# Moving GpSimd's result operations, the decay scan and the first loads in an eight-core decoder trunk

### What is the reference?

```python
# x (8, 2048, 1024) f32; two layers, each a token mixer and a squared-ReLU MLP
for i in range(2):
    mod = silu(c) @ ada_w[i] + ada_b[i]
    shift_t, scale_t, gate_t, shift_c, scale_c, gate_c = split(mod, 6)
    h = rmsnorm(x, norm_g[i, 0]) * (1.0 + scale_t) + shift_t
    y = gla_mixer(h, ...) if i == 0 else diff_mixer(h, cos, sin, ...)
    x = x + gate_t * y
    h = rmsnorm(x, norm_g[i, 1]) * (1.0 + scale_c) + shift_c
    x = x + gate_c * (square(relu(h @ mlp_w1[i])) @ mlp_w2[i])
return rmsnorm(x, final_g)

# gla_mixer, 4 heads, in chunks:
#   b = cumsum(log_sigmoid(a_lr @ w_a2 + b_a) / 16)     # the decay scan
#   q_dec = q * exp(b); k_intra = k * exp(-b)
#   o = mask(q_dec k_intra^T) v + q_dec state           # the chunk mask
#   y = (rmsnorm(o) * silu(r + b_r)) @ w_o
# diff_mixer, 8 heads, causal:
#   q, k = rope_partial(q), rope_partial(k)             # the rotation's sum
#   o = softmax(q1 k1^T) v - lam * softmax(q2 k2^T) v   # the result operations
#   y = (rmsnorm(o) * (1 - lambda_init)) @ w_o
```

### Which lines change?

The eight squares of the norm's first two pieces get eight buffers in place of two. GpSimd issues the second half of weight block 0 after the first x piece has landed, and block 2 after the whole of block 1; SyncE issues the second x piece after the first half of block 2. The decay scan becomes a tile of its own ("zs"), which stands behind a chunk's "CC". GpSimd's result operations ("E2") leave the tiles behind the last value step and go into the next slot, behind "R".

```diff
@@ start_tiles
-    out += [("a", 0), ("z", 0, 0)]
-    fill = [("v", 0, 0), ("v", 0, 1), ("ze", 0, 0), ("z", 0, 1), ("v", 0, 2), ("q", 0, 0), ("k", 0, 0), ("v", 0, 3),
+    out += [("a", 0), ("z", 0, 0), ("zs", 0, 0)]
+    fill = [("v", 0, 0), ("v", 0, 1), ("ze", 0, 0), ("z", 0, 1), ("zs", 0, 1), ("v", 0, 2), ("q", 0, 0), ("k", 0, 0), ("v", 0, 3),
             ("ze", 0, 1), ("q", 0, 1), ("k", 0, 1)]
@@ gla_tiles
+            zs = [[("zs", n, 0)], [("zs", n, 1)]]
...
+            zs = [[], []]
...
-        mid = early + [("CC", s, 1), ("OI", s, 0), f[0]] + z0 + [("CC", s, 2), ("OI", s, 1), f[1],
+        mid = early + [("CC", s, 1)] + zs[0] + [("OI", s, 0), f[0]] + z0 + [("CC", s, 2)] + zs[1] + [("OI", s, 1), f[1],
@@ att_tiles
             end = (h * PER_HEAD + STEPS.index((J, J))) // 2 + 1
+            put(end + 1, "E2", h, J)
             put(end + 1, "E3", h, J)
...
-    order = {"R": 0, "O": 1, "V": 2, "G": 4, "E4": 5, "E6": 6, "E3": 7, "E5": 8}
+    order = {"R": 0, "E2": 0.5, "O": 1, "V": 2, "G": 4, "E4": 5, "E6": 6, "E3": 7, "E5": 8}
...
-            tiles += av_tiles(av[0]) + items + av_tiles(av[1])
+            tiles += [e for e in items if e[0] == "E2"] + av_tiles(av[0])
+            tiles += [e for e in items if e[0] != "E2"] + av_tiles(av[1])
@@ av_tiles
-    return [("AV", st)] + ([("E1", h, J), ("E2", h, J)] if m == J else [])
+    return [("AV", st)] + ([("E1", h, J)] if m == J else [])
@@ two_squares
-    return nrm == 0 or (nrm == 1 and tb < 3)
+    return (nrm, tb) in ((0, 2), (0, 3), (1, 0), (1, 1), (1, 2))
@@ nsqb
+            if nrm == 0:
+                return Ub(4096 + 512 * k, 512)
@@ nsq_free
+            elif (nrm, tb) == (0, 1):
+                w.wait_ge(S["nsum"], S["nsum"].at(0, 0, k))
@@ by_pool
-            return two_squares(nrm, tb) and k % 2 == 0
+            return (nrm == 0 or two_squares(nrm, tb)) and k % 2 == 0
@@ project_vtok (ScalarE) and scale_q (VectorE)
+                if s == 1:
+                    w.wait_ge(S["nsum"], S["nsum"].at(0, 1, 7))
@@ VectorE's walk over the tiles
-                elif kind == "z":
+                elif kind == "zs":
                     decay_sums(*key)
@@ load (GpSimd)
                 if i == 2:
-                    w.wait_ge(S["d_w10"], 16)
+                    w.wait_ge(S["d_w11"], 16)
                 for half in range(2):
+                    if (i, half) == (0, 1):
+                        w.wait_ge(S["d_x0"], 16)
@@ x loads (SyncE)
                 if tb == 1:
-                    w.wait_ge(S["d_w11"], 16)
+                    w.wait_ge(S["d_w20"], 16)
```

### What does the profiler show before the change?

How to read it: one execution, slowest core, us unless ns; L and a number is a source line. 1 busy time by engine, 2 the same in 40 slices (tenths; PEclk the granted TensorE clock), 3 DMA queues, 4 the chain that set the end, 5 groups by cost and what they waited for, 6 DMA issues and landing times.

```text
span 2082.8 us, 35305 instructions; the slowest of 8 cores (2070.5 to 2082.8 us)
## 1 busy us (share of the span) xinstructions
PE 1789.9 (86%) x12136; PEld 920.9 (44%) x12136; DVE 1019.5 (49%) x1726; ACT 844.8 (41%) x1398; POOL 302.6 (15%) x328
## 2 busy tenths in 40 slices
PE   1685888778999999987778888888877999999997
PEld 0232433333444444433555555555553344444443
DVE  0343443445445455455546656656646554444455
ACT  1554445654211111344555555455567421111133
POOL 1121111111000000001332232232231000000000
PEclk9998899999999999999999989999999999999999
DMA  8922242023253444222000020020020222120113
GB/s 182 190 41 41 42 73 50 1 41 61 46 93 65 76 89 81 41 41 41 2 2 1 1 42 1 2 42 1 2 42 1 41 41 41 31 51 3 39 41 121
DMA packets 20091, 96.15 MB, mean 46 GB/s; under 512 B 1472, under 2 KB 1856, under 8 KB 10704
## 3 DMA queue, kind: packets, MB, share of 16 engines
q0 software_dynamic: 10368, 75.50, 19.7%
q1 hardware_dynamic: 9552, 18.40, 2.7%
HBM read 161.01 MB, written 8.39 MB: 81 GB/s over the span
## 4 chain that ended last, share of the span: by engine, by line
PE 63%; DVE 9%; issue 8%; ACT 7%; POOL 6%; DMA 5%; DVEq 1%; ACTq 0%; POOLq 0%; SPq 0%
PE ps L586 21%; PE ps L595 20%; PE ps L638 3%; PE ps L649 3%; DMA xTs<-xT 3%; PE ps L798 2%; PE ps L734 2%; DMA wsl<-wblk 2%; PE ps L667 2%; PE ps L685 2%; POOL U L1456 2%; DVE U L1211 2%; POOL U L1447 1%; PE ps L577 1%; PE ps L714 1%
## 5 line engine op out<-in xcount | busy, mean ns | idle before, releaser
L595 PE MATMUL ps<-U,wsl 128*128 128x512 bf16 x2048 | 449.2, 379 | 10.9 <-DVE xTs L1125 10.9
L586 PE MATMUL ps<-hTs,wsl 128*128 128x512 bf16 x2048 | 454.2, 382 | 5.0 <-DVE U L1113 4.0
L896 ACT ACTIVATE U<-ps 128x512 f32<-128x512 f32 x256 | 151.8, 596 | 439.5 <-PE ps L586 428.9
L595 PEld LDWEIGHTS ps<-U,wsl 128*128 128x128 bf16 x2048 | 199.5, 98 | 255.4 <-issue 17.0
L586 PEld LDWEIGHTS ps<-hTs,wsl 128*128 128x128 bf16 x2048 | 200.0, 98 | 246.7 <-issue 12.7
L1113 DVE SCALAR_TENSOR_TENSOR U<-ps,U 128x512 bf16<-128x512 f32 x256 | 175.9, 691 | 262.0 <-ACT U L896 261.9
L917 ACT ACTIVATE U<-ps 128x1024 bf16<-128x1024 f32 (+1 forms) x288 | 264.8, 976 | 69.6 <-PE ps L615 56.8
L1125 DVE SCALAR_TENSOR_TENSOR xTs<-ps,modv,xTs 128x512 f32<-128x512 f32 x256 | 192.0, 750 | 202.2 <-PE ps L595 201.4
L638 PE MATMUL ps<-U 128*128 128x129 bf16 x2176 | 161.8, 227 | 51.6 <-DVE U L1211 51.5
L638 PEld LDWEIGHTS ps<-U 128*128 128x128 bf16 x2176 | 142.4, 102 | 83.8 <-issue 65.8
L856 ACT ACTIVATE U<-xTs 128x512 bf16<-128x512 f32 x132 | 80.5, 628 | 130.9 <-DVE xTs L1125 79.6
(11 more groups left out here) (121 smaller groups left out, 1880.6 us busy)
## 6 DMA issues: line engine op xcount, KB each, us to landing
wsl<-wblk POOLq DMA_DIRECT2D x60, 1024.0 KB, 11.9
U<-wblk POOLq DMA_DIRECT2D x12, 1024.0 KB, 8.0
xTs<-xT SPq DMA_DIRECT2D x4, 2048.0 KB, 27.5
outT<-xTs SPq DMA_DIRECT2D x3, 2048.0 KB, 7.0
outT<-xTs SPq DMA_DIRECT2D x4, 512.0 KB, 4.8
U<-pos SPq DMA_DIRECT2D x4, 256.0 KB, 10.5
U<-cst SPq DMA_DIRECT2D x1, 256.0 KB, 4.1
U<-rw SPq DMA_DIRECT2D x1, 128.0 KB, 16.6
```

Source lines behind the costliest of these rows:

```text
L586: m = pe.matmul(PS[b], w1[:, k * 1024 + j * 128:k * 1024 + (j + 1) * 128], hT[:, k, cols(tb)], start=(k == 0), stop=(k == 7))
L595: m = pe.matmul(PS[b], w2[:, j * 1024 + dch * 128:j * 1024 + (dch + 1) * 128], hidb[u % 2][:, j, :], start=(j == 0), stop=(j == 7))
L896: act.activation(msqb[j % 2], PS[b], AF.Square).then_inc(S["msq"].sem, S["msq"].up(l, u, j))
```

### What were the times without the change?

| what | value |
|---|---|
| median of 3 runs | 2085.2 us |
| the profiled execution's own time | 2083.89 us |
| its span, slowest core (all cores) | 2082.8 us (2070.5 to 2082.8) |
| TensorE busy | 1789.9 us (86%) |
| VectorE busy | 1019.5 us (49%) |
| ScalarE busy | 844.8 us (41%) |
| GpSimd busy | 302.6 us (15%) |
| TensorE busy, 0 to 80 us | 29.67 us |
| TensorE busy, 80 to 130 us | 30.97 us |
| TensorE busy, 200 to 300 us | 82.36 us |
| TensorE busy, 1100 to 1200 us (attention) | 84.25 us |
| value matmuls (L638), idle before them, for the result copy (L1211) | 51.5 us |

### Did it help?

Run time went down by 0.54%.

The change makes the kernel faster by half a per cent: the ratio to the kernel before is 0.9946, 95% interval 0.9922 to 0.9970, that is 2074 us (2073.78 and 2074.87) beside 2085.6 us. The profiled execution took 2073.78 us, its slowest core 2072.7 us, where before 2082.8 us.

What follows compares the result with a forecast made beforehand. TensorE sets the end, busy 1789.9 of 2082.8 us, and the change acts on its idle stretches. 2085.2 - 7 (beginning) - 6 (GLA) - 5 (attention) = 2067 us, taken as 2068, range 2055 to 2082.

Steps and rivals of the forecast that it cites:

- The beginning: Start of the kernel: squares hide under weight transfers, modulation columns and third block start 6 to 7 us earlier; counted 7 us.
- may take back a little: Start of the kernel: the second x piece is issued later than before, which may reduce the 7 us gain; no size given.
- The GLA stage: TensorE waits 17.6 us for the chunk mask, partly behind VectorE's scan waiting for softplus; about a third counted, 6 us.
- Attention: Rotation sum 1.8 us earlier frees VectorE; a tenth of TensorE's 51.5 us of waits for the result copy counted, 5 us.
- The feared cost: Attention: later result operations hold ScalarE at the squares and VectorE at the next copy, 1.28 us in some 16 places, 20 us.
- The way to the other side: Later result operations cost 20 us and the late second x piece eats the beginning's gain, about 2095 us; chance of slower 0.08.

Runs made afterwards that it cites:

- the second x piece at 50.4 us: The changed kernel with the second x piece waiting for block 1's first half and block 2 waiting for that piece; 0.9872, median 2058.90 us.

### Why was the prediction right in its total and wrong in its terms?

The forecast was 2068 us (2055 to 2082) as 7 us from the beginning, 6 us from the GLA stage and 5 us from attention. Measured were 2074 us, inside the range, by terms that measured alone are 21 us lost, 27 us gained and 2 to 3 us gained; the last two together gave 32 us. The total came out because two errors of opposite sign cancelled, and that is luck. **The main cause of the gain is the decay scan's new place behind the chunk's mask: with it alone the kernel took 2057.3 us in place of 2084.6 us (ratio 0.9878, interval 0.9858 to 0.9897). What holds the total down is the new beginning: with it alone the kernel took 2105.7 us (1.0104, 1.0085 to 1.0124).**

**The beginning: wrong in sign.** The forecast had the first x piece land ahead of most of the first two weight blocks at no cost to them, so that the modulation columns and the load of the third weight block (block 2) could start near 39 us, 6 to 7 us earlier, and with them all that follows. It took the later issue of the second x piece for something that "may take back a little". Both steps failed.
- Once a row of weight halves is under way, one lands every 6.4 to 7.7 us, with x beside them or without. In the changed kernel no weight half was on its way from 13.5 to 20.2 us, while x landed alone, and the first half behind that gap took 10.7 us. This moved the fourth half from 34.8 to 44.9 us. The modulation columns were done about 4 us earlier than before (46.1 in place of 50.2 us), for their squares were out of the way, but block 2 was issued at 45.4 us as before, and the third x piece landed 6 us later, not earlier.
- The second x piece was then gated on a half of block 2. It was issued at 55.8 us beside five weight halves still on their way, and took 38 us; before it was issued at 34.9 us with no weights beside it and took 10.5 us. TensorE idled 33.7 us for its squares.
- With only that gate put back the kernel took 2058.9 us, against 2074: this gate is 14 to 15 of the 21 us. With the whole old beginning the kernel took 2052.6 us, so the rest of the new beginning costs another 5 to 6 us. With it the third x piece lands at 100 us and not at 94 us, and the second GLA step starts at 145.9 us in place of 142.6 us. That accounts for some 3 us; where the others arise stays open, and the new order of loads and the eight buffers were not measured apart.

The DMA window of the changed kernel from 56 to 92 us, by queue (packets, MB, share of 16 engines' time), shows how the two streams share:

```profile
q0 software_dynamic: 696, 5.05, 83.3%
q1 hardware_dynamic: 873, 1.79, 17.2%
```

Weights (q0) and x (q1) moved packets in numbers not far apart, but a weight packet holds 7.3 KB (5.05 MB / 696) and an x packet 2.1 KB, so x got a quarter of the bytes. The Trainium skill, "DMA: Bandwidth & Descriptors", section "Queues, rings and completion order", says that each engine takes turns between its queue rows a whole packet at a time; these counts agree with that.

**The GLA stage: right mechanism, mis-sized.** The forecast took a third of TensorE's 17.6 us of waits for the chunk mask, 6 us; the scan's new place alone gave 27 us.
- VectorE's list had the scan ahead of the mask, and it works the list in order: in the fourth step the scan ran at 282.26 us after a wait of 1.85 us, the mask at 283.40 us, and TensorE's next scores at 283.95 us after a wait of 1.42 us. The scan stood for ScalarE's softplus, 59.2 us in 12 waits, and the mask behind it was late each time. With the scan behind the mask it stands there for 12.9 us in the changed kernel. TensorE's waits for the mask fall from 17.6 to 4.8 us, and to 4.0 us with the scan moved alone: three quarters of them go, not a third.
- The forecast had no term for the clock. From the second GLA step to the first MLP the kernel with the scan moved alone is 26.5 us shorter, of which 11.6 us are idle time of TensorE and 14.9 us its busy time: the granted clock rose from 0.91 to 0.95. In the kernel before, the trace has eleven spells at half clock (1.2 GHz, a reading of 0.50) in this stretch, 54.6 us in all. The ten short ones start within 1.3 us of the end of an idle gap of TensorE of 1.3 to 3.1 us, nine of them waits for the mask. With the scan moved two spells are left, 27.3 us in all, and the longer one starts in an 11.4 us wait for weights that both kernels have.
- The Trainium skill, "TensorE: Matmul & The Clock Gate", section "What's actually happening", has the gate set by how busy the engine has been recently, at one of two levels; the spells just told read 0.50 and the rest 1.00, and they start in or behind idle time, which agrees.

**Attention: right in mechanism and nearly in size.** The forecast had GpSimd's sum of the rotation, no longer behind a result, free VectorE for the next result copy, and took a tenth of TensorE's 51.5 us of waits for that copy. VectorE's waits for the sum fell from 19.3 to 0.8 us. The result operations' new place alone gave a ratio of 0.9985 (0.9974 to 0.9997), some 3 us, and 5 us of stage length, where 5 us was forecast. The feared cost is there, small: ScalarE stands some 46 us longer at the squares of the later results, and TensorE waits 4.7 us longer for probabilities, against 6.9 us less for the result copy.

**The way to the other side** was a kernel of about 2095 us, in which the later result operations hold ScalarE and VectorE for 20 us while "the second x piece comes late and eats the gain of the beginning". Its first half did not come, as just told. Its second half did: the piece came late by 48 us. That this did not make the kernel slower is owed to the scan, whose gain was more than four times the forecast.

### What carries over to other kernels?

Where an engine runs in order, an instruction that waits long for another engine belongs behind those whose inputs are ready, above all if TensorE waits for them; in this kernel the gaps removed paid twice, once as idle time and once as granted clock (11.6 and 14.9 us on the slowest cores). Before gating a transfer on another's landing, list what will be in the queues when the gate opens: a 2 MB piece took 10.5 us without weights beside it and 38 us beside a burst of 1 MB weight halves. And a sum of terms that comes out right says little for its terms; align the traces by matmul, since a difference of 11 us was made of 21 lost and 32 gained.

### What did the runs show that I had not expected?

- A late landing is free up to the next wait: with the second x piece at 50.4 us or 76.3 us the kernel took the same 2058.9 us, as the third piece near 100 us ended the wait in both; at 93.8 us it cost 15 us.
- Around TensorE's wait for the second x piece (61.5 to 95.2 us) its clock stood at half for 37.5 us on end: it fell 4.9 us into the wait and rose 8.7 us after it. The window of the changed kernel:

```profile
66.40:103.90 37.50, 7.25 (x16) 2.00 (x16) 1.91 (x2) 4.56 (x9) 4.15 (x4) 0.50 1.00 247
```

- The weight halves kept their pace of about 7 us with x queued beside them (in the changed kernel halves landed at 55.7, 63.4, 70.5, 77.3, 84.2 us, with x from 55.8 us on). But with x issued just ahead of them, at 44.6 us, the first of them landed at 60.0 us in place of 55.7 us, and all later ones some 4 us later too. So the weights paid for the sharing there as well.
